# Channels by token tiles regrouped through device memory, and the final sum split 384 to 640 between VectorE and TensorE

### Which function is being tuned?

```python
h = _rmsnorm(x, p['g_pre_mix']) * (1 + sc1) + sh1
pa, pq, pk, pv, pc = jnp.split(h @ p['w_in'], IN_SPLITS, axis=-1)
...
yc, _ = _s5(pc, p, state)          # u = pc.reshape(b_, l_, SSM_G=16, SSM_CH=16)
...
h = _rmsnorm(x, p['g_pre_ffn']) * (1 + sc2) + sh2
x = x + g2 * _rmsnorm(_moe(h, p), p['g_post_ffn'])
# _moe: sum over a token's 8 expert rows (gates are inside the rows) + shared expert
```

### Which lines change?

The channels are computed for one tile of 128 tokens at a time (five series of eight steps, the weight load taking 128 neighbouring columns of `hT`), copied to one of two SBUF tiles, stored to `pcD` in device memory by ScalarE's queue, and loaded from there by SyncE in eight transfers at the end of `attend`'s list, in pieces of 16 numbers, into the layout `k.pc`. `project` ends only when the stores have landed, and `scan`'s TensorE waits for the loads. In `combine` VectorE sums 384 columns and TensorE 640 (two banks); the last tile arrives in three pieces, and VectorE sums the first and last tile piece by piece; the gate is multiplied in before the norm is known, so that one operation over 1024 columns scales and adds `x1`; GpSimd has no part; and the last tile's left sum comes after the finish of the tile before it.

```diff
...
     ss, rms, rstd = (sb(n, [P, NT]) for n in ("ss", "rms", "rstd"))
     vt = [sb(f"v_tile{i}", [P, D_B]) for i in range(2)]
     kctx = vt[1]
+    pct = [sb(f"pc_tile{i}", [P, D_C]) for i in range(2)]
+    pc_sent = [sem(f"pc_sent{i}") for i in range(2)]
     bsp, jj = sb("bsp", [P, NH_A]), sb("jj", [P, KC])
     lane_i, cq = sb("lane_i", [P, 1], I32), sb("cq", [P, 1])
     wspT = k.wsp
...
     jobs += qk("q", [2]) + [("mod", 7), ("ada", 8)] + qk("q", [3]) + [("mod", 8), ("ada", 9)]
     jobs += qk("k", [0]) + [("mod", 9), ("ada", 10)] + qk("k", [1]) + [("mod", 10), ("ada", 11)]
     jobs += qk("k", [2]) + [("mod", 11)] + qk("k", [3]) + [("kctx", 0)]
-    jobs += [("v", t) for t in range(NT)] + [("pc", s) for s in range(4)]
+    jobs += [("v", t) for t in range(NT)] + [("pc", t) for t in range(NT)]
     at = {job: n for n, job in enumerate(jobs)}
     NB = 3
     last_of = {("in", 0): ("pa", NT - 1), ("in", 1): ("q", (3, 1)), ("in", 2): ("k", (3, 1)),
-               ("in", 3): ("v", NT - 1), ("in", 4): ("pc", 3)}
+               ("in", 3): ("v", NT - 1), ("in", 4): ("pc", NT - 1)}
     before = {what: [w for w, z in loads if z == slot and use_of[w] == use_of[what] - 1] for what, slot in loads}
     def w1(what):
...
             for r in range(4):
                 sp.dma_start(k.Vw[r * KC:(r + 1) * KC, t, :, :],
                              grid[r:GR:4, KC0[t]:KC0[t] + KC, :].rearrange("h c d -> c h d")).then_inc(k.v_in, 16)
+        for par in range(2):
+            sp.wait_ge(pc_sent[par], 16 * ((NT + 1 - par) // 2))
         sp.wait_ge(rot_out, 32)
         sp.wait_ge(lag_out, 16 * (2 * Q - 1))
         sp.wait_ge(mat_out, 48)
...
                 to = k.vD[i * P:(i + 1) * P, :] if i < CTX_T else k.outs["new_v"][0, 0].rearrange("s h d -> s (h d)")
                 act.dma_start(to, dst[:, :]).then_inc(v_sent[i % 2], 16)
             elif kind == "pc":
-                act.activation(k.pc[0:NC, :, 2 * i:2 * i + 2, :].rearrange("p g s c -> p s g c"),
-                               src[0:NC, :].rearrange("p (s g c) -> p s g c", s=2, c=CH), ACT.Copy).then_inc(acc_taken, 1)
+                if i >= 2:
+                    act.wait_ge(pc_sent[i % 2], 16 * (i // 2))
+                act.activation(pct[i % 2][:, :], src[:, 0:D_C], ACT.Copy).then_inc(acc_taken, 1)
+                act.wait_ge(acc_taken, n + 1)
+                act.dma_start(k.pcD[i * P:(i + 1) * P, :], pct[i % 2][:, :]).then_inc(pc_sent[i % 2], 16)
         act.wait_ge(kctx_sent, 16)
         act.wait_ge(v_sent[0], 48)
         act.wait_ge(v_sent[1], 32)
...
                                          start=(kk == 0), stop=(kk == KD - 1))
                     end(last)
-        def channels(w, s2):
-            out = begin("pc", s2)
-            for s in (2 * s2, 2 * s2 + 1):
-                for kk in range(KD):
-                    last = pe.matmul(out[0:NC, (s % 2) * D_C:(s % 2 + 1) * D_C], lhsT=hT[:, kk, s:TOK:Q],
-                                     rhs=w[:, kk, 0:D_C], start=(kk == 0), stop=(kk == KD - 1))
+        def channels(w, t):
+            out = begin("pc", t)
+            for kk in range(KD):
+                last = pe.matmul(out[:, 0:D_C], lhsT=hT[:, kk, t * P:(t + 1) * P], rhs=w[:, kk, 0:D_C],
+                                 start=(kk == 0), stop=(kk == KD - 1))
             end(last)
         w = weights("in", 1)
         columns("q", w, [0])
...
                                  start=(kk == 0), stop=(kk == KD - 1))
             end(last)
         w = weights("in", 4)
-        for s2 in range(4):
-            channels(w, s2)
+        for t in range(NT):
+            channels(w, t)
         pe.wait_ge(wsp_taken, 1)
         pe.wait_ge(vn_ready, 1)
         pe.wait_ge(K_taken, 1)
...
         for s in range(Q):
             sp.dma_start(k.near[s * CH:(s + 1) * CH, :, :].rearrange("p g (t c) -> p g t c", c=CH),
                          k.lagD[:, :, Q - 1 - s:2 * Q - 1 - s, :]).then_inc(k.near_in, 16)
+
+        for s in range(Q):
+            sp.dma_start(k.pc[0:NC, :, s, :], k.pcD.rearrange("(i s) (g c) -> s i g c", s=Q, c=CH)[s]).then_inc(k.pc_in, 16)
     @block.gpsimd
     def _(pool):
...
                                     ident[0:NR, 0:NR])
             last.then_inc(yT_t, 1)
+        pe.wait_ge(k.pc_in, 16 * Q)
         for n in range(3):
             channels(n)
         pe.wait_ge(mats_in, 48)
...
 def combine(nc, k, a):
+
     scope = ExitStack()
     sb = k.scoped(scope)
     gate = k.gates
...
     W = TOPK * D
     stage = [rings[:, 0:W], rings[:, W:2 * W], k.downs[:, :, :].rearrange("p u n -> p (u n)")]
     NS_ = len(stage)
-    sums = [sb(f"sums{i}", [P, 512]) for i in range(2)]
-    sq = sb("sq", [P, 512])
+    DV = 384
+    DP = D - DV
+    sums = [sb(f"sums{i}", [P, DV]) for i in range(2)]
+    gated = [sb(f"gated{i}", [P, D]) for i in range(2)]
+    sq = sb("sq", [P, DP])
     ss, total, rms, rstd = sb("ss4", [P, NT, 2]), *(sb(n, [P, NT]) for n in ("total", "rms3", "rstd3"))
     gate_in, out_sent = k.gate_in, k.out_sent
-    parts_in = [[k.sem(f"parts_in{t}_{j}") for j in range(2)] for t in range(NT)]
-    summed, right_ready, left_ready, sums_sq, total_ready, rms_ready, scaled, out_v, out_p = (
-        k.sem(n) for n in ("summed", "right_ready", "left_ready", "sums_sq", "total_ready", "rms_ready", "scaled", "out_v", "out_p"))
+
+    pieces = [[(0, 4), (4, 8)]] * (NT - 1) + [[(0, 4), (4, 6), (6, 8)]]
+    parts_in = [[k.sem(f"parts_in{t}_{j}") for j in range(len(pieces[t]))] for t in range(NT)]
+    summed, right_ready, left_ready, sums_sq, total_ready, rms_ready, scaled, out_ready = (
+        k.sem(n) for n in ("summed", "right_ready", "left_ready", "sums_sq", "total_ready", "rms_ready", "scaled", "out_ready"))
     block = scope.enter_context(nc.Block())
     dst = [k.outs["y_s"][0][t * P:(t + 1) * P, :] for t in range(4)] + [k.outs["y_p"][0]]
     rows = k.yD.rearrange("(p r) n -> p (r n)", r=2 * TOPK)
+
+    def right(t):
+        return k.psum[:, 2 * (t % 2):2 * (t % 2) + 2, :].rearrange("p b n -> p (b n)")[:, 0:DP]
     @block.sync
     def _(sp):
...
             if t >= NS_:
                 sp.wait_ge(summed, t - NS_ + 1)
                 sp.wait_ge(right_ready, t - NS_ + 1)
-            for j in range(2):
-                half = slice(j * W // 2, (j + 1) * W // 2)
-                sp.dma_start(stage[t % NS_][:, half], rows[t * P:(t + 1) * P, half]).then_inc(parts_in[t][j], 16)
+            for j, (lo, hi) in enumerate(pieces[t]):
+                cols = slice(lo * D, hi * D)
+                sp.dma_start(stage[t % NS_][:, cols], rows[t * P:(t + 1) * P, cols]).then_inc(parts_in[t][j], 16)
         for t in range(NT):
-            sp.wait_ge(out_p if t % 2 else out_v, t // 2 + 1)
+            sp.wait_ge(out_ready, t + 1)
             sp.dma_start(dst[t], k.accs[:, t, :]).then_inc(out_sent, 16)
         sp.wait_ge(out_sent, 16 * NT)
...
         for t in range(NT):
             if t >= 2:
                 pe.wait_ge(scaled, t - 1)
-            pe.matmul(bank[t % 2][:, :], lhsT=ident[:, :], rhs=k.accs[:, t, 512:D], start=True, stop=False)
-            for j in range(TOPK):
-                if j % (TOPK // 2) == 0:
-                    pe.wait_ge(parts_in[t][j // (TOPK // 2)], 16)
-                last = pe.matmul(bank[t % 2][:, :], lhsT=ident[:, :], rhs=stage[t % NS_][:, j * D + 512:(j + 1) * D],
-                                 start=False, stop=(j == TOPK - 1))
+                pe.wait_ge(sums_sq, 2 * (t - 1))
+            spans = [(2 * (t % 2), DV, DV + 512), (2 * (t % 2) + 1, DV + 512, D)]
+            for b, lo, hi in spans:
+                pe.matmul(bank[b][:, 0:hi - lo], lhsT=ident[:, :], rhs=k.accs[:, t, lo:hi], start=True, stop=False)
+            for piece, (first, end) in enumerate(pieces[t]):
+                pe.wait_ge(parts_in[t][piece], 16)
+                for j in range(first, end):
+                    for b, lo, hi in spans:
+                        last = pe.matmul(bank[b][:, 0:hi - lo], lhsT=ident[:, :], rhs=stage[t % NS_][:, j * D + lo:j * D + hi],
+                                         start=False, stop=(j == TOPK - 1))
             last.then_inc(right_ready, 1)
     @block.scalar
...
             act.wait_ge(left_ready, t + 1)
             if t:
                 act.wait_ge(sums_sq, 2 * t)
-            act.activation(sq[:, :], k.accs[:, t, 0:512], ACT.Square, accum_out=ss[:, t, 0:1]).then_inc(sums_sq, 1)
+            act.activation(sq[:, 0:DV], k.accs[:, t, 0:DV], ACT.Square, accum_out=ss[:, t, 0:1]).then_inc(sums_sq, 1)
             act.wait_ge(right_ready, t + 1)
             act.wait_ge(sums_sq, 2 * t + 1)
-            act.activation(sq[:, :], bank[t % 2][:, :], ACT.Square, accum_out=ss[:, t, 1:2]).then_inc(sums_sq, 1)
+            act.activation(sq[:, :], right(t), ACT.Square, accum_out=ss[:, t, 1:2]).then_inc(sums_sq, 1)
             act.wait_ge(total_ready, t + 1)
```

(45 more changed lines are left out.)

### Where does the old version spend its time?

The page is one execution under the profiler, slowest core; times in us unless marked ns, Lnnn a source line. Parts: engine busy times, 40 slices in busy tenths (PEclk is TensorE's granted clock), DMA queues, the critical chain, the costliest instruction groups (busy, mean ns, idle before and its releaser), DMA issues. The chain is left out here.

```text
span 1360.3 us, 26784 instructions
## 1 busy us (share of the span) xinstructions
PE 1263.7 (93%) x8878; PEld 719.5 (53%) x8878; DVE 538.8 (40%) x1726; ACT 315.5 (23%) x675; POOL 320.3 (24%) x387
## 2 busy tenths in 40 slices
PE   4999999888989979999999999999999999999665
PEld 3545554856754534555555555555555555555322
DVE  1274188386814454233333333333223232323068
ACT  4121010165122211222222222222222222222111
POOL 4021330140010000233333333333233333333101
PEclk9899899989999979999999999999999999999879
DMA  9935933671256230844795898999899999773295
GB/s 350 278 125 186 256 116 125 179 202 69 82 211 245 82 150 6 319 168 159 287 412 228 323 412 344 413 365 415 340 416 376 411 413 373 276 287 127 79 430 225
DMA packets 98345, 349.10 MB, mean 257 GB/s; under 512 B 22661, under 2 KB 27924, under 8 KB 78976
## 3 DMA queue, kind: packets, MB, share of 16 engines
q1 hardware_dynamic: 76832, 301.89, 58.3%
q0 software_dynamic: 20608, 45.09, 9.0%
q10 hardware_dynamic: 864, 1.57, 0.3%
HBM read 484.32 MB, written 46.87 MB: 391 GB/s over the span
## 5 line engine op out<-in xcount | busy, mean ns | idle before, releaser
L1974 PE MATMUL banks<-rings,hT 128*64 128x256 f32 x3712 | 422.0, 380 | 4.6 <-DMA rings<-w_e_up 2.7
L1974 PEld LDWEIGHTS banks<-rings,hT 128*64 128x64 f32 x3712 | 266.9, 137 | 188.8 <-issue 70.7
L1997 PE MATMUL banks<-downs,hT 128*64 128x512 f32 x928 | 224.0, 604 | 1.0 <-issue 0.4
L1837 POOL DMA_INDIRECT h<-h2D,toks x117 | 118.4, 1012 | 428.3 <-DVE kept L1901 415.7
L1864 ACT ACTIVATE hT<-banks 128x512 f32<-128x512 f32 x116 | 69.3, 597 | 378.6 <-PE banks L1961 378.6
L1850 POOL DMA_INDIRECT yD<-hT,dest x116 | 118.3, 1020 | 133.6 <-ACT hT L1878 130.6
L1934 DVE COPY hT<-banks 128x128 f32<-128x128 f32 x116 | 33.9, 292 | 288.5 <-PE banks L1985 288.5
L1878 ACT ACTIVATE hT<-banks,gain 128x512 f32<-128x512 f32 x116 | 79.7, 687 | 181.8 <-PE banks L1997 181.8
L1997 PEld LDWEIGHTS banks<-downs,hT 128*64 128x64 f32 x928 | 56.9, 138 | 68.5 <-issue 68.5
L1891 DVE COPY info<-wparts 128x20 bf16 x118 | 21.5, 182 | 154.5 <-issue 153.4
L772 PE MATMUL banks<-hT,rings 128*128 128x512 f32 (+1 forms) x256 | 74.6, 452 | 0.0
(11 more groups left out here) (454 smaller groups left out, 1469.7 us busy)
## 6 DMA issues: line engine op xcount, KB each, us to landing
rings<-w_e_gate SPq DMA_DIRECT2D x116, 1024.0 KB
rings<-w_e_up SPq DMA_DIRECT2D x116, 1024.0 KB
downs<-w_e_down SPq DMA_DIRECT2D x116, 1024.0 KB
rings<-w_ada SPq DMA_DIRECT2D x12, 2048.0 KB, 9.6
rings<-yD SPq DMA_DIRECT2D x8, 2048.0 KB, 17.2
rings<-w_in SPq DMA_DIRECT2D x4, 2048.0 KB, 10.8
rings<-matD SPq DMA_DIRECT2D x3, 2048.0 KB, 15.0
matD<-rings SPq DMA_DIRECT2D x2, 2048.0 KB
```

The costliest lines, as they stand in the source:

```text
L1837: pool.indirect_dma_start(out=xg[u], out_offset=None, in_=k.h2D, bounds_check=2 * TOK - 1, oob_is_err=False, in_offset=bass.IndirectOffset ...
L1974: last = pe.matmul(bank[par][h * SB:(h + 1) * SB, 0:F].rearrange("p (x f) -> p x f", x=2), lhsT=lhsT, rhs=w[:, kk, :, h * FH:(h + 1) * FH] ...
L1997: last = pe.matmul(bank[4 + par][h * SB:(h + 1) * SB, :], lhsT=hidT[par][:, kk, :], rhs=down[:, kk * D + h * 512:kk * D + (h + 1) * 512], ...
```

### How long did it take before?

| what | value |
|---|---|
| time, median of 3 (lowest to highest) | 1363.73 us (1357.82 to 1364.16) |
| the profiled execution, its span | 1362.18 us, 1360.3 us |
| TensorE, VectorE, ScalarE, GpSimd busy, share of the span | 93%, 40%, 23%, 24% |
| `project`: channels on TensorE | 236.2 to 264.0 us |
| `attend`: first instruction of SyncE | 267.40 us |
| `scan`: first instruction of SyncE | 332.89 us |
| `scan`: VectorE waits for the table `sinT` from memory | 7.3 us, once |
| `combine`: first load issued, last VectorE instruction ends | 1287.73 us, 1357.22 us |
| `combine`, one tile on VectorE: reduction, addition, two scalings, last addition | 7.17, 0.69, 2 x 0.75, 1.22 us |

### What was predicted before the run?

The prediction took TensorE to set the end of `project` and VectorE that of `combine`; 1363.7 - 10 + 2 - 4 = 1352 us, between 1342 and 1364, with a chance of 0.71 for faster by over 0.5%.

### What happened to the run time?

The edit saved 0.85% of the run time.

The changed kernel takes 1353.07 us in the median of 20 runs (1347.28 to 1361.79), the kernel before 1363.95 us in the median of 20 (1357.82 to 1371.35). The ratio is 0.9915, with a 95% interval of 0.9896 to 0.9933, which is 11.6 us of 1363.95 (the two medians are 10.9 us apart). The profiled execution of the changed kernel took 1347.28 us, its span 1345.5 us.

The account below looks back on a forecast made before the run.

Parts of the forecast that it names:

- 10 us less in `project`: `project`: channels end near 253.6 us, gating and VectorE's last pass near 257, so the stage ends some 10 us earlier.
- 2 us more for the regrouping: Before `scan`: regrouping lasts until 322 to 326 us, `scan` starts at 322.9 us; 2 us charged, the least sure term.
- 4 us less in `combine`: `combine`: with 384 columns for VectorE, the last tile should end near 1353 us instead of 1357.
- TensorE's work falls to 17.4 us: `project`: five series for eight leave 80 entries taking 17.4 us, against 128 taking 27.79 us, if products keep two entries.
- the stores of 128 KB per tile follow each series and should land by then: `project`: the channel stores should have landed when gating and VectorE's last pass end, near 257 us.
- 40 us for 10,240 pieces: Loads back before `scan`: 64-byte pieces priced at 63 ns each, an upper bound if shorter pieces cost less.
- the way to the other side: Pieces cost 100 ns or more, regrouping 64 us, `scan` waits about 25 us, kernel near 1375 us; slower: chance 0.11.
- the tile's work would come near the pace of the loads: `combine`: VectorE's tile falls from 10.7 us to about 9.4, near the 4 MB loads' pace of 9.8 us.
- the 9.4 that the prediction gave: `combine`: VectorE's time for a tile in us with 384 columns, the reduction taking 5.4 us of it.

### Why was the prediction right, and which of its steps were not?

The forecast was 1352 us by three terms: 10 us less in `project`, 2 us more for the regrouping, 4 us less in `combine`. The median came out at 1353.07 us. The direction and the two places of the gain were right. That the sum came so close was luck: each of the three terms was off (the gain in `project` 2.8 us too large, the charge 2 us too large, the gain in `combine` 1.5 us too small), and the errors cancelled.

**The main cause.** The kernel is faster because two stages end earlier, each by work taken off the engine that closed it. In `project` TensorE computes the channels in five series of products instead of eight, 17.43 us for 27.79; with this part alone the kernel took 0.9953 of the time before (0.9926 to 0.9981), 6.4 us less. In `combine` VectorE sums 384 columns instead of 512 (5.45 us for 7.17), which takes 0.8 us off a tile where the loads then set the pace, at 9.8 us a tile, and 1.7 us off each of the last two, where they don't; `combine` fell from 72.6 to 67.1 us, and with this part alone the ratio was 0.9964 (0.9937 to 0.9991), 4.9 us less.

**10 us in `project`: TensorE's part was right, the stretch fell by 7.2 us.** That TensorE's work falls to 17.4 us, at an unchanged time per product, was right (17.43 measured). The step that failed is "the stores of 128 KB per tile follow each series and should land by then". It looked at when SyncE had issued its gathers and not at how long these kept the transfer engines busy. They were full (a share of 1.06 to 1.08) until 258 us, the last store was not issued before 258.5 us, and the stage closed 4.4 us after TensorE's last product instead of 1.2, its last 3.5 us a wait of SyncE for the store. It was not the two SBUF buffers, although the trace shows ScalarE waiting 9.7 us for them: with five buffers the stage took 24.0 us from the first channel product, as with two (23.9). With five buffers and the gathers moved behind the stage it took 20.8 us, 10.4 less than the 31.2 before: the forecast of 10 us would have held.

**2 us for the regrouping: nothing.** The prediction priced a 64-byte piece at the 63 ns that a 512-byte piece had taken in the trace of the kernel before, called that an upper bound, and then used it for a charge: 40 us for 10,240 pieces, to the beginning of `scan`. A 64-byte piece took 10.3 ns of an engine (7,851 of them in 8 us at a share of 0.63), the loads were over by 300 us, and `scan`, which needs them, began at 327 us. The 27 us of slack also dispose of the way to the other side, that `scan` would wait. The page "DMA: Bandwidth & Descriptors" of the Trainium skill, section Specifications, puts the smallest transfer at line rate at 512 bytes, with a read-modify-write below. This case agrees in that 64-byte pieces move fewer bytes, but the step is small and 512-byte pieces are not at line rate either: at full share the 64-byte pieces would move 98 GB/s (62 / 0.63) and the 512-byte ones 129 (66 / 0.51), while the 4 MB loads of `combine` move 428 GB/s (4.19 MB in 9.8 us). The first two are estimates from two stretches of 8 us; where the page and these rows differ, the rows decide.

**4 us in `combine`: 5.5.** That the tile's work would come near the pace of the loads, 9.8 us a tile, was right, and for the second to the fourth tile they set it. The term was mis-sized at the end, where no load is waited for: VectorE's own work on a tile came to 8.8 us (1311.34 to 1320.16 us in the changed kernel) and not to the 9.4 that the prediction gave without adding it up, and the last tile's two short reductions took 0.97 us each, where 5.4 us for eight rows had let one expect 1.35 for two. Of the 5.5 us, 3.9 are the split: with 512 columns again and all else kept, the stage took 71.0 us instead of 67.1 (one trace each, where untouched ones lie up to 2 us apart). The remaining 1.6 lie in the fused last operation, the order and GpSimd's absence, which no run separates. One part of it can be read from the timeline of the kernel before, in the last tile:

```profile
1352.42 2.34 POOL L2110 TENSOR_TENSOR mixedT<-mixedT,x 128x1024 f32<-128x1024 f32 x1 [18.65 <-DVE mixedT L2095]
...
1352.97 2.34 DVE L2094 SCALAR_TENSOR_TENSOR mixedT<-mixedT,rstd,gates 128x512 f32<-128x512 f32 x1
```

The same VectorE operation took 0.75 us when GpSimd was idle. Started 0.55 us into GpSimd's addition of tile 3, it took 2.34, 1.6 us more on the path to the end, as much as the whole remainder. The kernel with the channels alone changed, which keeps the old sum, shows the same 2.34 us. In the changed kernel GpSimd does nothing there, and no VectorE operation stretches. That taking GpSimd out is what brings the 1.6 us is read from these rows and not tested by a run. The page "SBUF — State Buffer" of the Trainium skill, section "SBUF: two separate sides", says that the pair of ports shared by VectorE and GpSimd is an exclusive lock held for a whole instruction, for a VectorE operation with two SBUF inputs against a GpSimd operation that reads SBUF, and that the one that starts later blocks. The row agrees nearly: VectorE's operation, which reads two tiles in SBUF, ends 0.55 us after GpSimd's (1355.31 and 1354.76 us), where a full block would leave its whole 0.75. GpSimd's addition of tile 1, which started 0.17 us into a reduction of VectorE with one input, was not held up by it (2.36 us beside 2.34).

### What carries over to other kernels?

Before adding a transfer that a stage must wait for, look at the DMA share of the stage's last microseconds and not at the issue times: a store of 128 KB behind full engines moved the end of this stage by 3.2 us, and an engine's long wait for a buffer (9.7 us) was only the mirror of it. A layout that costs an engine eight passes can be had with five and a detour through memory in small pieces, if the loads back have a whole stage to hide in; here they were done 27 us ahead. When one engine closes every tile of a loop, shifting work from it shortens a tile in the middle only until the next limit is reached, here the loads at 9.8 us a tile; the last tiles, whose data are there, gain in full.

### What did the runs show of the hardware that was not expected?

The granted clock of TensorE early in `scan` differs from run to run of the same instructions, and with it the stage. Busy time by stretch in the kernel before, whose `scan` begins at 332.89 us, and then in the kernel with the sum alone changed, whose `scan` begins at 335.70 us; both have the same `scan` and the same stages ahead of it:

```profile
329.00:332.00 3.00, 2.91 (x35) 2.16 (x33) 0.34 (x2) 2.15 (x4) 0.00 (x0) 1.00 0.00 0
336.00:339.00 3.00, 3.00 (x29) 2.38 (x29) 0.00 (x0) 0.98 (x4) 0.00 (x0) 1.00 1.02 420
346.00:350.00 4.00, 4.00 (x25) 3.70 (x25) 3.85 (x9) 0.00 (x0) 0.00 (x0) 0.62 0.59 223
```

```profile
332.00:335.00 3.00, 2.75 (x34) 2.01 (x31) 0.49 (x2) 2.00 (x4) 0.00 (x0) 1.00 0.02 5
339.00:342.00 3.00, 3.00 (x18) 2.36 (x17) 0.00 (x0) 0.79 (x4) 0.00 (x0) 0.50 1.00 406
353.00:357.00 4.00, 4.00 (x22) 3.04 (x23) 0.61 (x2) 0.00 (x0) 0.00 (x0) 0.50 0.00 0
```

In the first the clock stayed at 1.00, the level of 2.4 GHz, until 346 us and dipped for some microseconds. In the second it fell to 0.50, the level of 1.2 GHz, 3 us after the stage began and stayed there until about 357 us, and TensorE got through 18 records in 3 us, where the first had 29 at the same distance from the start of the stage. TensorE had done much the same before in both: 2.91 and 2.75 us busy of the last full 3 us of `attend`, then about 1 us idle at the change of stage. `scan` took 60.6 us in the one and 66.9 us in the other. Of the eight traces of this study five had `scan` at 60.6 to 61.9 us and three at 66.9 to 68.4. This one stage moves a single run by 5 to 8 us, as much as either half of the change, so a part worth 5 us can only be read from stage lengths or from many runs. What decides the clock there was not tried.

The other surprise is the reduction: over eight rows it took 1.77 ns for each number read (5.45 us for 3,072), over four 1.82 (2.80 us for 1,536), and over two 1.26 (0.97 us for 768). With 512 columns it was 1.75, 1.80 and 1.20. A reduction cut into pieces of two rows is thus cheaper for each number than a whole one; the additions that the pieces need (0.56 us each) take that back.
